# Other places for slab splits, row loads and tile transposes in a two-block transformer kernel

### What is the reference?

```python
def conv_glu_ffn(h, w_in, conv_w, conv_b, w_out):
    gate, val = jnp.split(h @ w_in, 2, axis=-1)
    gate = conv3(gate, conv_w) + conv_b           # depthwise, along the tokens
    return (jax.nn.gelu(gate, approximate=True) * val) @ w_out

# first block, for each of 2 layers (i = 0: neighborhood, i = 1: differential attention)
x = x + rms_norm(attention(rms_norm(x, g[0])), g[1])
x = x + rms_norm(conv_glu_ffn(rms_norm(x, g[2]), ...), g[3])
x = x + sigmoid(rms_norm(x, g[4]) @ ple_w_gate) * (p @ ple_w_proj)

# second block
h = h + 0.5 * swiglu(rms_norm(h, ln_ffn1), w1_gate, w1_up, w1_down)
h = h + concat([recurrence(u), latent_attention(u)]) @ w_out      # u = rms_norm(h, ln_mix) @ w_in
h = h + 0.5 * swiglu(rms_norm(h, ln_ffn2), w2_gate, w2_up, w2_down)
h = h + sigmoid(rms_norm(h, ln_ple) @ w_ple_gate) * (p @ w_ple_proj)
out = rms_norm(h, ln_final)
```

### What was edited?

Slab splits, row loads, normalizations and transposes are put in other places; every engine does the same arithmetic as before.

- At the start the seven loads of gain rows are issued by ScalarE ahead of its first squares, not by the queue that issues the slabs; TensorE turns these rows before the first tile of x; ScalarE splits a fourth slab before it copies out the first two column banks, and copies those out at the beginning of `attention0`.
- ScalarE no longer splits the third slab of the next phase between the two tiles' parts at the end of a phase; it does so at the start of `ffn`.
- VectorE takes the third slab's remainder ahead of the first hidden tile, not after its convolution, and the fourth slab's remainder ahead of the low part of the first hidden tile, not after it.
- VectorE normalizes both tiles before the parts of the first at the end of an FFN phase (only the one ahead of the mixer is normalized there).
- In the FFNs after an attention phase, TensorE turns tile 1 after both halves of the first products of tile 0, not between them.

```diff
--- before.py
+++ after.py
@@ -134,9 +134,9 @@
         layer = ph // 3 if ph < 6 else 0
         if kind == "ple":
             stage(f"pp{ph}", 4)
-        norm_stage(ph, 0)
         if ph == 0:
             stage("vec", 1)
+        norm_stage(ph, 0)
         B[ph] = len(slabs)
         if kind in ("na", "da"):
             mat = w["na_w_qkv" if kind == "na" else "da_w_qkv"][0]
@@ -446,7 +446,6 @@
         def _(sp):
             for t in range(T):
                 sp.dma_start(x[:, t, :], w["x"][0, t * P:(t + 1) * P, :]).then_inc(x_loaded[t], 16)
-            early_rows(sp)
             for n, (src, k, c, _) in enumerate(slabs):
                 if n == RAW:
                     tap_rows(sp)
@@ -669,7 +668,6 @@
                 post(ph, 1)
                 pre(ph + 1, 1)
                 tile_parts(ph + 1, 0)
-                feed(b + 7)
                 tile_parts(ph + 1, 1)
 
             def gated_end(ph):
@@ -683,7 +681,6 @@
                 tile_parts(ph + 1, 0)
                 gates(ph, 1, 1)
                 pre(ph + 1, 1, (1,))
-                feed(b + 7 if ph == 5 else 0)
                 tile_parts(ph + 1, 1)
 
             def mixer_end():
@@ -753,6 +749,8 @@
 
             def attention0():
                 b = B[0]
+                columns_out(0, 0)
+                columns_out(0, 1)
                 columns_out(0, 2)
                 columns_out(0, 3)
                 feed(b + 5)
@@ -1004,6 +1002,7 @@
                     hT_part(G["om"] + t, t, 0)
 
 
+            early_rows(act)
             for t in range(T):
                 pre(0, t)
             act.dma_start(z(11864, 12120), bass.AP(w["da_lambda"].tensor, 0, [[0, P], [1, 256]])).then_inc(lam_loaded, 16)
@@ -1015,9 +1014,7 @@
             tile_parts(0, 0)
             feed(1)
             tile_parts(0, 1)
-            feed(3)
-            columns_out(0, 0)
-            columns_out(0, 1)
+            feed(4)
             act.wait_ge(rot_ready, 1)
             act.activation(trig[:, :, :, :].rearrange("p a b c -> p (a b c)"), rot, ACT.Sin).then_inc(trig_ready, 1)
             act.wait_ge(lam_sum, 1)
@@ -1414,6 +1411,7 @@
             def ffn(ph, kind):
                 b, c0, d0 = B[ph], B[f"tiles{ph}"], B[f"down{ph}"]
                 layer = ph // 3
+                feed(b + 3)
                 for c in range(FT):
                     g, j = up_bank(ph, c), c // 2
                     if c == FT - 1 and ple_next(ph):
@@ -1431,8 +1429,6 @@
                                                       in1=dst[:, 1:S], op0=ALU.mult, op1=ALU.add))
                         dve.scalar_tensor_tensor(out=dst[:, 0:S - 1], in0=src[:, 1:S], scalar=tap[2],
                                                  in1=dst[:, 0:S - 1], op0=ALU.mult, op1=ALU.add).then_inc(conv_done, 1)
-                    if c == 0:
-                        feed(b + 3)
                     if c >= 2:
                         dve.wait_ge(hid_hi_done, c0 + c - 1)
                     full(dve, g + 1)
@@ -1443,7 +1439,7 @@
                     evacuated(dve, g + 1)
                     dve.wait_ge(act_done, c0 + c + 1)
                     dve.tensor_tensor(hid, glu[:, c % 2, :], hid, ALU.mult).then_inc(hid_done, 1)
-                    if c % 2 == 0 and c:
+                    if c % 2 == 0:
                         feed(b + 3 * j + 4)
                     dve.wait_ge(hid_hi_done, c0 + c + 1)
                     dve.tensor_tensor(aux_lo[:, c % 2, :], hid32[:, c % 2, :], aux_hi[:, c % 2, :].bitcast(F32),
@@ -1462,9 +1458,9 @@
                             xv = x[:, t, q * 512:(q + 1) * 512]
                             dve.scalar_tensor_tensor(out=xv, in0=acc[:, 2 * t + q, :], scalar=0.5, in1=xv,
                                                      op0=ALU.mult, op1=ALU.add).then_inc(x_ready, 1)
-                normed(ph + 1, 0)
+                for t in range(T):
+                    normed(ph + 1, t)
                 tile_parts(ph + 1, 0)
-                normed(ph + 1, 1)
                 feed(nb + 5 if ple_next(ph) else nb + 2)
                 tile_parts(ph + 1, 1)
 
@@ -2016,9 +2012,9 @@
             def ffn(ph):
                 b0, c0 = B[ph], B[f"tiles{ph}"]
 
-                def first_tile(kh, cs=range(2)):
+                def first_tile(kh):
                     pe.wait_ge(part_ready, H[f"n{ph}.0"] - 1 + kh)
-                    for c in cs:
+                    for c in range(2):
                         for i in range(2):
                             pe.wait_ge(hi_done, b0 + i + 1)
                             v = w_hi[:, (b0 + i) % RING, :].rearrange("p (k n) -> p k n", k=KT)
@@ -2066,13 +2062,11 @@
 
                 if PHASES[ph - 1] in ("na", "da"):
                     keep_busy(5)
+                first_tile(0)
                 if PHASES[ph - 1] in ("na", "da"):
-                    first_tile(0, (0,))
                     turn_x(ph, 1)
-                    first_tile(0, (1,))
                     first_tile(1)
                 else:
-                    first_tile(0)
                     first_tile(1)
                     turn_x(ph, 1)
                 second_tile(0)
@@ -2221,9 +2215,9 @@
                             turn_x(8, 0)
 
             pe.wait_ge(ident_ready, 1)
-            turn_x(0, 0)
             pe.wait_ge(rows_loaded, 16 * 7)
             turn(G["vec"], [vrow[0:N_EARLY, :]])
+            turn_x(0, 0)
             for ph, kind in enumerate(PHASES):
                 if kind in ("na", "da"):
                     if ph == 0:
```

### What does the profiler show before the change?

The page is one execution under the profiler, slowest core; times in us unless marked ns, Lnnn a source line. Parts: engine busy times, 40 slices in busy tenths (PEclk is TensorE's granted clock), DMA queues, the critical chain, the costliest instruction groups (busy, mean ns, idle before and its releaser), DMA issues. The chain is left out here.

```text
span 1297.8 us, 17412 instructions
## 1 busy us (share of the span) xinstructions
PE 1231.9 (95%) x6886; PEld 1056.2 (81%) x6886; DVE 931.2 (72%) x1108; ACT 639.5 (49%) x914; POOL 123.1 (9%) x246
## 2 busy tenths in 40 slices
PE   6999899999999989999999999999789789999997
PEld 5889788888779977888887888888668678888885
DVE  6656688788876778987778766665747967666666
ACT  5555544444666664444447544443546444444444
POOL 3000310000120001000003000000115410000002
PEclk8999999999999999999999999999899899999999
DMA  9644275555355335655554455553333335555550
GB/s 271 185 144 130 82 252 194 195 195 194 101 176 195 105 123 170 229 183 182 183 180 171 160 197 194 195 190 134 121 123 130 98 98 175 182 184 179 184 191 33
DMA packets 149012, 214.49 MB, mean 165 GB/s; under 512 B 4410, under 2 KB 114428, under 8 KB 148932
## 3 DMA queue, kind: packets, MB, share of 16 engines
q1 hardware_dynamic: 145756, 205.65, 47.6%
q0 software_dynamic: 1632, 4.71, 1.4%
q10 hardware_dynamic: 1544, 3.02, 0.7%
HBM read 212.30 MB, written 1.06 MB: 164 GB/s over the span
## 5 line engine op out<-in xcount | busy, mean ns | idle before, releaser
L1059 DVE TENSOR_TENSOR w_lo<-raw,w_hi 128x2048 fp32r<-128x2048 f32 (+1 forms) x195 | 444.2, 2287 | 29.2 <-ACT w_hi L611 29.1
L2049 PE MATMUL work<-hT_both,w_hi 128*128 128x512 f32 x1280 | 455.1, 398 | 0.0
L611 ACT ACTIVATE w_hi<-raw 128x2048 fp32r<-128x2048 f32 (+1 forms) x195 | 368.1, 1894 | 4.5 <-DMA raw<-in_na_w_qkv 2.4
L2051 PE MATMUL work<-hT_both,w_lo 128*128 128x256 f32 x1280 | 359.1, 281 | 0.0
L2049 PEld LDWEIGHTS work<-hT_both,w_hi 128*128 128x128 f32 x1280 | 240.5, 188 | 58.6
L2051 PEld LDWEIGHTS work<-hT_both,w_lo 128*128 128x128 f32 x1280 | 241.7, 189 | 3.0
L1653 PE MATMUL acc<-w_hi,aux_hi 128*128 128x512 f32 x384 | 151.5, 394 | 3.0 <-DVE aux_lo L1449 3.0
L1654 PE MATMUL acc<-w_lo,aux_hi 128*128 128x512 f32 x384 | 150.4, 392 | 0.0
L1655 PE MATMUL acc<-w_hi,aux_lo 128*128 128x512 f32 x384 | 149.6, 390 | 0.0
L1423 DVE TENSOR_REDUCE Z<-work 128x256 f32<-128x512 f32 x88 | 60.5, 687 | 96.6 <-PE work L2051 87.6
L899 ACT ACTIVATE aux_hi<-Z 128x256 fp32r<-128x256 f32 x88 | 36.8, 419 | 133.7 <-DVE Z L1445 133.7
(11 more groups left out here) (232 smaller groups left out, 1819.7 us busy)
## 6 DMA issues: line engine op xcount, KB each, us to landing
raw<-in_ffn_w_in SPq DMA_DIRECT2D x44, 1024.0 KB, 5.9
raw<-in_ffn_w_out SPq DMA_DIRECT2D x22, 1024.0 KB, 5.0
raw<-in_w_gate SPq DMA_DIRECT2D x22, 1024.0 KB, 5.5
raw<-in_w_up SPq DMA_DIRECT2D x22, 1024.0 KB, 6.0
raw<-in_w_down SPq DMA_DIRECT2D x22, 1024.0 KB, 5.0
raw<-in_na_w_qkv SPq DMA_DIRECT2D x12, 1024.0 KB, 7.5
raw<-in_da_w_qkv SPq DMA_DIRECT2D x12, 1024.0 KB, 5.6
raw<-in_ple_w_gate SPq DMA_DIRECT2D x8, 1024.0 KB, 5.1
```

The source lines that it names most:

```text
L611: act.activation(w_hi[:, n % RING, 0:size], raw[:, n % RAW, 0:size], ACT.Copy).then_inc(hi_done, 1)
L1059: dve.tensor_tensor(w_lo[:, n % RING, 0:size], raw[:, n % RAW, 0:size], w_hi[:, n % RING, 0:size].bitcast(F32), ALU.subtract).then_inc(lo_ ...
L2049: pe.matmul(b.rearrange("p (e s) -> p e s", e=2), v[0][:, k, cols(c % 2)], hT_both[:, k, :, :], start=k == 0, stop=False)
L2051: ins = pe.matmul(b[:, 0:S], v[1][:, k, cols(c % 2)], hT_hi[:, k, :], start=False, stop=k == KT - 1)
```

### How long did it take before?

| what | before |
|---|---|
| time, median of 3 runs | 1299.59 us (1296.96 to 1300.28) |
| profiled execution, own time | 1299.59 us |
| span of the profile | 1297.8 us |
| granted TensorE clock, mean | 0.986 |
| PE busy (matmuls) | 1231.9 us, 95% |
| DVE (VectorE) busy | 931.2 us, 72% |
| ACT (ScalarE) busy | 639.5 us, 49% |
| remainders of slabs on DVE (L1059) | 195 x 2287 ns = 444.2 us |
| coarse halves of slabs on ACT (L611) | 195 x 1894 ns = 368.1 us |
| HBM traffic | 164 GB/s over the span |

### Did it help?

The kernel now needs 1.1% more time.

The changed kernel took 1313.03 us (median of 4 runs, 1312.65 to 1313.32) against 1299.93 us before (median of 4 runs). The ratio is 1.0108, with a 95% interval of 1.0095 to 1.0121, so it is about 1.1% slower. The direction was forecast; the time lies just above the range.

The account below looks back on a forecast made before the run. TensorE, busy 95% of the span, was taken as the bound, so only its waits count. 1299.6 + 10 (seams) + 1.5 (normalization) - 2 (start) = 1309, lowered for overlap to 1307.5 us, range 1300.5 to 1313.

Parts of the forecast that it names:

- The low part comes 2.9 us later behind attention, 2.1 us later in the other two FFNs (10 us in all): Seams into the four FFNs: moved slab splits delay `aux_lo`, two seams at 2.9 us and two at 2.1 us, 10 us.
- The start gives back 2 us: Start: earlier slabs end ScalarE's 2.13 us wait, perhaps TensorE's 2.44 us; issues cost perhaps 0.4 us; net -2 us.
- Normalizing both tiles first adds about 1.5 us ahead of the mixer: Ahead of the mixer: the first tile's parts also wait for the second norm; 1.5 us allowed, with no row pricing it.
- Moving tile 1's transpose costs nothing: FFNs after attention: tile 1's transpose behind one more set of eight matmuls fits in TensorE's time there, costing nothing.
- Some waits will overlap: Whole kernel: some of the added waits coincide, so the sum of 1309 us was lowered to 1307.5 us.
- The sum of the steps: Whole kernel: 1299.6 + 10 (seams) + 1.5 (normalization) - 2 (start) = 1309 us, before the allowance for overlap.

### Why the prediction had the direction right and the size wrong

The main cause of the slower kernel is one instruction's place. VectorE takes the remainder of the fourth slab (2.29 us) ahead of the low part of the first hidden tile, and TensorE's first down product waits for that low part. With this move alone in the kernel before, the time rose by a ratio of 1.0056 (about 7.3 us); with this move alone undone in the changed kernel, the ratio fell from 1.0108 to 1.0064 (5.7 us), and the loss at the four first down products from 12.0 to 1.9 us. With all slab splits of the seams put back it was 1.0040, so the seams' splits are about 8.8 of the 14.0 us that the ratio 1.0108 stands for (13.1 by the medians).

Two steps of the forecast failed, and both made the kernel slower than forecast. What TensorE's new waits would do to its clock was put at nothing and cost 4.3 us. The start was put at a gain of 2 us, and TensorE was 1.2 us behind at the end of the first attention phase. A deduction of 1.5 us for overlap had no row behind it. Against that stand 1.5 us less than forecast at the first SwiGLU FFN and, by luck, 2.7 us within the mixer, so the total came out 5 us above the forecast of 1307.5 us, and not further.

- **The low part comes 2.9 us later behind attention, 2.1 us later in the other two FFNs (10 us in all): the mechanism was right, and so nearly was the size, but for one FFN.** TensorE's wait at the first down product went from at most 0.8 us to 3.24 us behind attention, with the clock's effect held off it cost 2.6 us at either place, and 1.9 us in the last FFN. In the first SwiGLU FFN only 0.6 us were lost. Set against TensorE's place, the low part came 1.2 us later there, and 2.5 us later in the last FFN. TensorE ran part of the second tile's up products at half clock there in both kernels (PEclk 0.72 over 727 to 733 us before, and 0.72 over 738 to 744 us after); in the changed kernel VectorE waited 0.77 us for these products ahead of its second reduction, so the third slab's remainder could pass in time that VectorE had left. That this is the reason is argued from the trace and not tested.
- **Missing from the sum: what the wait did to TensorE's clock.** It was put at nothing, though the trace of the kernel before has a case of it: behind the 2.44 us wait for `vecT` in the first attention phase the products took 0.63 us, with a granted clock of 0.66 over 44 to 49 us. In the changed kernel, behind the wait of 3.24 us, the products took 0.63 us each instead of 0.39; the granted clock was 0.50 over 172 to 178 us and 0.57 over 523 to 527 us. With 2.75 us of dummy products in the wait it was 1.00 in both stretches, and the loss at the two places fell from 5.3 and 4.2 us to 2.6 and 2.6. So 2.7 and 1.6 us were the clock. The Trainium skill, page "TensorE: Matmul & The Clock Gate" (Part 1, The HAM clock gate), says that "the default state is throttled, and activity releases the throttle", with the two states at 1.2 and 2.4 GHz; the traces agree, by the 0.50 and 1.00 just given. By the penalty in the Trainium skill, page "TensorE: Matmul & The Clock Gate" (Terms), half of the time spent at half clock, an estimate is 3.0 us for the first stretch (6 us at 0.50) and 1.7 us for the second (4 us at 0.57); the measured 2.7 and 1.6 decide.
- **The start gives back 2 us: wrong in sign.** The prediction counted the earlier slabs, took the fourth slab's split as coming sooner, and expected this to remove a wait of 2.44 us that TensorE has for `vecT`. It left out that in ScalarE's program this split now stands ahead of the copies of the first column banks. ScalarE waited 8.21 us for that slab, the first copies came at 33.66, and TensorE's first scores waited 4.40 us for them. At the end of the first attention phase TensorE was 1.2 us behind the kernel before. With only the copies put back in front it was 1.7 us ahead, so the copies' place costs 2.9 us. The Trainium skill, page "PSUM — Partial Sum Buffer" (Engine vs sequencer instructions), says that ScalarE's queue is strict FIFO; the traces agree, since the first bank's copy ran at 20.99 with the copies in front and at 33.66 behind the split. The 1.7 us are not the forecast gain, though they look like it. With the copies in front ScalarE no longer waited for the third slab, as forecast, but the wait for `vecT` was still 2.45 us, and TensorE was 0.2 us ahead until the end of the phase, where 1.5 us came from a stretch at full clock in place of partly half. All five profiled kernels with the changed start have these 1.5 us, so its edits may bring them; by what path is not shown. Nor did the fourth slab's load go out sooner: it waits until VectorE has freed a raw buffer, and started at 19.05 us in the changed kernel against 18.35 before.
- **Normalizing both tiles first adds about 1.5 us ahead of the mixer: right, and nearly so in size.** TensorE's wait for the first tile's parts went from 1.81 to 2.97 us, so 1.2 us are shown. It is 3.0 us in each of the five profiled kernels with this order and 1.8 us in both without it. The lag stepped by 1.9 us there in the changed kernel, and by 1.0 to 1.4 us in the other four with this order. The order was not undone by itself.
- **Moving tile 1's transpose costs nothing: nothing against it was seen.** No step of the lag over 0.3 us stands between that transpose and the first down product.
- **"Some waits will overlap", 1.5 us off the sum: without ground.** The sum of the steps was 1309 us, and no row showed an overlap. The measured 1313.03 us lie 4 us above that sum.

The steps of TensorE's lag add up to 12.4 of the 12.7 us between the spans. The mixer's part of it, -2.7 us behind its start, is no effect of the change that was shown: the kernel before ran more of those stretches at half clock (PEclk 0.83 over 928 to 948 us and 0.86 over 1018 to 1043 us, against 0.91 and 0.93 in the changed kernel), and the two other profiled kernels with the change's splits, the one with dummy products and the one with the copies put back, gained only 0.4 us there. What stays open is how the 5.2 us (3.2 to 7.1) outside the seams' splits divide among start, normalization and chance of the clock; of the normalization 1.2 us are shown.

### What carries over to other kernels?

On an in-order engine a prefetch's conversion should stand behind the small result that the next product waits for, even when the slab is already there: here 2.29 us of remainder ahead of a 0.42 us low part, done four times, cost 5.7 to 7.3 us. When an instruction that waits for a load is moved forward in an engine's program, list what it passes: every short copy that it now precedes inherits the load's wait (8.21 us here). And price a new TensorE wait twice, once for itself and once for the half clock that may follow it (1.6 to 2.7 us behind waits of about 3.2 us); look for such a case in the trace of the kernel before (0.66 over 5 us behind a wait of 2.44 us here). Before a gain is credited to an edit, look whether the wait that it was meant to remove is gone: with the copies put back, 1.5 of the 1.7 us at the end of the first attention phase came with the clock, and the wait was still there.

### What did the runs show of the hardware that was not expected?

A longer wait of TensorE was not charged by its length alone, and the charge was not steady. Behind a wait of 3.24 us the clock was half (0.50 over 6 us); behind one of 2.41 us, with the remainder's move alone, it stayed at 1.00 in the first layer and fell to 0.76 (over 7 us) in the second; behind one of 2.44 us in the kernel before it was 0.66 over 5 us; behind waits of 1.33 and 1.75 us the products ran at 0.39 us. The time given to the clock moved by 1 to 2.3 us between executions of kernels with the same work at a place, as at the end of the first attention phase (1.3 us between the kernel before and the one with the remainder's move alone, which start alike), in the mixer (2.3 us) and at the second layer's first down product (4.2 against 5.3 us). So an edit worth 2 to 3 us could be seen in its trace and not in the total: the 2.9 us of the column copies came out as 1.0101 (1.0086 to 1.0116) against 1.0108 (1.0095 to 1.0121).
